# PSUM banks for the turns of queries and keys in a two-layer flow backbone

## The chip, the cores and the metric

The kernel runs on one core of one Trainium2 chip. The metric is device time in microseconds, of whole executions; a profile of one execution is read beside it. The engines are named as in the profile: PE (TensorE matmuls; PEld is its weight load), ACT (ScalarE), DVE (VectorE), POOL (GpSimd) and SP (SyncE, which issues most of the transfers).

## What is computed

Two post-norm layers run over 128 context tokens and 256 latent tokens together (384 tokens of width 1024, all in float32). What matters of a layer is its front:

```
shift, scale, gate, ... = silu(cond) @ w_mod + b_mod      # six rows of 1024
h   = x * (1 + scale) + shift
p   = h @ w_in                                            # 3456 columns for three groups of heads
        neighbourhood attention   q k v    6 heads x 64
        retention                 q k v g  6 heads x 64   (scores, states over chunks of 128, swish gate)
        differential attention    q k v    4 heads x 64   (queries and keys of latent tokens rotated)
y   = concat(heads) @ w_out ; x = LN(alpha * x + gate * y)
x   = LN(alpha * x + gate2 * hier_moe(...))               # 32 experts, two chosen for each token
```

Behind the front stands a stage of 16 pairs of experts, whose weights (3 MB an expert) are streamed from HBM.

## The kernel before

PSUM is one tensor of eight banks of 512 float32 columns (`ps`, L538). Each engine has a program of its own, and semaphores order them. The order of the front is written out by `front_order()` (L231): a list of numbered jobs and steps that PE, ACT and DVE all walk in the same order, each doing its part. A job is a group of PE instructions that fills one bank, and a drain, by ACT or DVE, that copies the bank to SBUF. Kinds of job:

- `xT` turns the input, `pN` projects with tokens on the partitions (L1119), `pT` projects with columns on the partitions (L1112: eight chunks, 16 matmuls in the profile, 384 tokens wide).
- `ck`, `cdk`, `nkc`, `dqT`, `dkT` and `rkT` are transposes (L1139). `dqT` and `dkT` turn the rotated queries and keys of differential attention, two blocks each, three tiles a block (three transposes); `rkT` turns the retention keys, three blocks of three.
- `mod` is a chunk of a modulation product (L1050), eight to a block; block 1 goes to bank 7 and block 2 to bank 6.

All jobs except `xT` and `mod` take banks 6 and 7 in turn (L241), and their drains go to ACT and DVE in turn unless one is named. Ahead of each job PE waits (`bank_free`, L1040) for the drain of the last job that had the same bank (`before_in_bank`, L319). So of four transposing jobs in a row in two banks, the third waits for the drain of the first.

Between the jobs stand the steps of attention (`att`, 21 units: scores L1215 and L1208, transposes of the probabilities, products with values). The scores of the first unit wait for the drains of all four `dqT` and `dkT` (L1200), and write banks 0 to 3. After the last unit come `pT` 9 and 10 (retention queries), in the first layer the modulation products of the next layer (`early`, bank 5), then `rkT` 0 to 2, in the first layer the small products `columns` (L1084), `pT` 11 (the last block of retention queries, the last transposed projection), and then the `mod` jobs, between which the retention steps stand: `states` (L1145, writes banks 0 and 1, L1152), `scores` (L1156, banks 0 to 3) and `out`.

SP issues the weight loads in one fixed order (L975 on); ahead of each it waits until the buffer that the load takes is released, which for projection and modulation weights is the count of jobs that PE has finished (L788), later the products with `w_out` (L1308) and the experts' products.

Lines that the prediction's steps touch: L241, L275, L300 and L302 (banks), L1040 (PE's wait for a bank), L1139 (transposes), L1112 (transposed projection), L1050 (modulation), L1084 (small products), L1145 to L1154 (states), L1200 and L1215 (first scores), L1380 (products with the first experts' rows), L1793 (ACT's drain), L2023 (DVE's drain).

Of the kernel before, what the change touches and what calls it, by code (L numbers as in the profile page):

```python
# [82 lines left out]
U_RET, U_RQ, U_RQ2 = SPLIT + 1, SPLIT + 5, SPLIT + 6  # L83
# [147 lines left out]
def front_order():  # L231


    jobs, drains, banks, order = [], [], [], []
    plain = []

    def job(kind, what, where, to=None):
        jobs.append((kind, what, where))
        plain.append(0)
        drains.append(to or ("act", "dve")[len(plain) % 2])  # L240
        banks.append(6 + (len(plain) - 1) % 2)  # L241
        order.append(("job", len(jobs) - 1))

    def turn(t):

        for b in range(2):
            jobs.append(("xT", t, b))
            drains.append("dve" if (t, b) == (2, 1) else "act")
            banks.append(4 + b)
            order.append(("job", len(jobs) - 1))  # L250

    def mod(b, ch):
        jobs.append(("mod", b, ch))
        drains.append("act" if ch == CH - 1 else None)
        banks.append(8 - b)
        order.append(("job", len(jobs) - 1))

    def wide(u, t, to=None):
        job("pN", u, t, to)

    turn(0)
    for t in range(TILES):
        for u in range(3):
            wide(u, t, "act")
            if u == 1:
                if t + 1 < TILES:
                    turn(t + 1)
                if t:
                    order.append(("rope", t))
    job("ck", 0, None, "act")  # L270
    job("cdk", 0, None, "act")
    order.append(("lambda", 0))
    job("pT", 0, 3, "act")
    for n, (kind, b) in enumerate((("dqT", 0), ("dqT", 1), ("dkT", 0), ("dkT", 1))):
        job(kind, b, None, ("dve", "act")[n % 2])  # L275
    beside = [("pT", cb, 3 + cb // 2) for cb in range(1, 6)]
    beside += [("pN", u, t) for u in (6, 7) for t in range(TILES)] + [("nkc", 0, None)]
    assert len(beside) == N_DIFF
    beside += [("pN", u, t) for u in range(U_RET, U_RQ) for t in range(TILES)]
    each = [1] * N_DIFF + [2] * 3 + [1] * 6  # L280
    assert len(beside) == sum(each) and len(each) == N_ATT
    extra = {N_DIFF + 2: ("dmom", 0), N_DIFF + 3: ("tables", 0), N_DIFF + 4: ("tables", 1), N_DIFF + 5: ("tables", 2),
             N_DIFF + 6: ("tables", 3)}
    for u in range(N_ATT + 2):
        order.append(("att", u))
        if u in extra:
            order.append(extra[u])
        if u < N_ATT:
            for x in beside[:each[u]]:
                job(*x)  # L290
            beside = beside[each[u]:]
        else:
            job("pT", 9 + u - N_ATT, U_RQ)
            if u == N_ATT:
                order.append(("kx", 0))
        if u in EARLY_AFTER:
            order.append(("early", EARLY_AFTER[u]))
    late = [(b, ch) for b in range(1, MOD_BLOCKS) for ch in range(CH)]
    for b in range(3):
        job("rkT", b, None, "act")  # L300
    order.append(("columns", 0))
    job("pT", 11, U_RQ2)  # L302
    order.append(("swish", 0))
    for n, step in ((4, ("states", 0)), (2, ("scores", 0)), (2, ("scores", 1)), (0, ("out", 0)), (3, ("scores", 2)),
                    (0, ("out", 1)), (3, ("out", 2)), (len(late), None)):
        for x in late[:n]:
            mod(*x)
        late = late[n:]
        if step:
            order.append(step)  # L310
    return jobs, drains, banks, order


JOBS, DRAIN, BANK, FRONT = front_order()
DRAINED = {e: [sum(d == e for d in DRAIN[:n + 1]) for n in range(len(JOBS))] for e in ("act", "dve")}
JOB_NO = {k: n for n, k in enumerate(JOBS)}
# [148 lines left out]
def build(nc, x_prompt, x_sample, c, cache_na_k, cache_na_v, state_ret, cache_diff_k, cache_diff_v, c_ctx,  # L465
# [12 lines left out]
    with ExitStack() as ctx:  # L478
# [64 lines left out]
        def at(base, *dims):  # L543
            n = math.prod(dims)
            v = arena[:, base:base + n]
            if len(dims) == 2:
                return v.rearrange("p (a b) -> p a b", a=dims[0])
            if len(dims) == 3:
                return v.rearrange("p (a b c) -> p a b c", a=dims[0], b=dims[1])
            return v  # L550
# [3 lines left out]
        rqT, rkT = at(RQT, 3, TOKENS), at(RKT, 3, TOKENS)  # L554
# [270 lines left out]
        def wait_drained(eng, l, *whose):  # L825

            for e, done in (("act", job_act), ("dve", job_dve)):
                own = [DRAINED[e][j] for j in whose if DRAIN[j] == e]
                if own:
                    eng.wait_ge(done.sem, done.at(l, max(own)))  # L830
# [205 lines left out]
        def _(pe):  # L1036
# [105 lines left out]
            def half(h):  # L1142
                return slice(64 * (h % 2), 64 * (h % 2) + 64)

            def ret_states(l):  # L1145

                pe.wait_ge(kx_ready.sem, kx_ready.at(l, 1))
                pe.wait_ge(exp_done.sem, exp_done.at(l, N_ATT))
                for i, t in enumerate((1, 2, 0, 0)):
                    for h in range(RET_HEADS):  # L1150
                        col = (i % 2) * 3 * HD + (h // 2) * HD
                        mm = pe.matmul(ps[half(h), i // 2, col:col + HD], kx[:, i, h * HD:(h + 1) * HD],  # L1152
                                       pn[:, t, C_RV + h * HD:C_RV + (h + 1) * HD], start=True, stop=True)
                mm.then_inc(state_ready.sem, 1)  # L1154
# [496 lines left out]
            for l in range(DEPTH):  # L1651
                pe.wait_ge(row_copied.sem, row_copied.at(l, 2 * (0)))
                for kind, i in FRONT[2:] if l else FRONT:
                    if l == 0 and kind == "job" and i == JOB_NO["pN", 0, 0]:
                        early_columns(0)
                        keep_clock(512)
                    if kind == "job":
                        front_job(l, i)
                    elif kind == "att":
                        if N_DIFF <= i < N_ATT or i < N_DIFF and i % 2 == 0:  # L1660
                            scores(l, i)
                        if N_DIFF + 1 < i <= N_ATT:
                            probs_T(l, i - 1)
                        if i >= 2:
                            values(l, i - 2)
                        if 1 <= i <= N_DIFF + 1:
                            probs_T(l, i - 1)
                    elif kind == "early":
                        if l + 1 < DEPTH:
                            early_mods(l + 1, *i)  # L1670
                    elif kind == "columns":
                        if l + 1 < DEPTH:
                            early_columns(l + 1)
                    elif kind == "states":
                        ret_states(l)
                    elif kind == "scores":
                        ret_scores(l, i)
                    elif kind == "out":
                        ret_out(l, i)
# [1210 lines left out]
```

## Time and profile before

| | us |
|---|---|
| median of 3 runs | 1089.81 |
| lowest and highest run | 1088.01 and 1091.3 |
| the profiled execution, its own time | 1089.13 |
| span of the profiled execution | 1087.3 |
| PE busy in the span | 1038.8 |

The span runs from the first to the last instruction that the profile has; the time of an execution holds some 2 us more around it. In the timeline, a row is a run of instructions of one line: start, length from the first start to the last end, engine, line, operation, output and input, their number, and in brackets the idle time ahead of it with what ended that. Matmuls overlap, so one may start before the row ahead of it has ended.

### The profile page before, as it was taken

The numbers are of one execution on the slowest core, as the hardware profiler recorded it, in microseconds if no ns is written. First come the engines' busy times: TensorE is split into PE (matmuls) and PEld (weight loads), VectorE is DVE, ScalarE is ACT, GpSimd is POOL, SyncE is SP. The second block draws the span as 40 slices with busy tenths as digits, with TensorE's granted clock in tenths as the row PEclk, the third lists the DMA queues.
The fourth block names the chain that finished last, engine by engine and source line by source line (L and its number), as shares of the span: only waits on it lengthen the run. The fifth ranks groups of instructions, "written<-read, shape, count | busy, mean of one in ns | idle before, by whom it ended". The sixth has DMA issues, their size and how long they took to land.

```text
span 1087.3 us, 16556 instructions
## 1 busy us (share of the span) xinstructions
PE 1038.8 (96%) x6604; PEld 688.9 (63%) x6605; DVE 418.3 (38%) x1010; ACT 233.1 (21%) x562; POOL 184.4 (17%) x190
## 2 busy tenths in 40 slices
PE   8999999999999999989989999999999999998885
PEld 2766877547866665546548577774787666655542
DVE  0033446225875221121164344542586622112117
ACT  0322325120021111111233233432001211111123
POOL 0123402005011111111111200200501121111112
PEclk9999999999999999999999999999998999999998
DMA  8995942698989999999979922226897999999993
GB/s 353 285 289 112 335 165 93 250 377 292 387 351 387 418 419 418 418 417 417 403 271 278 321 79 78 92 89 232 285 423 307 366 419 420 418 417 420 418 381 161
DMA packets 101682, 338.63 MB, mean 311 GB/s; under 512 B 20220, under 2 KB 61260, under 8 KB 69476
## 3 DMA queue, kind: packets, MB, share of 16 engines
q1 hardware_dynamic: 87456, 309.31, 73.8%
q0 software_dynamic: 13280, 25.08, 7.2%
q10 hardware_dynamic: 868, 3.15, 0.7%
q8 instruction: 54, 0.88, 0.3%
q14 instruction: 24, 0.20, 0.1%
HBM read 333.60 MB, written 28.25 MB: 333 GB/s over the span
## 4 chain that ended last, share of the span: by engine, by line
PE 77%; DMA 13%; SPq 5%; DVE 2%; ACT 1%; issue 1%; DVEq 0%; ACTq 0%
PE ps L1119 18%; PE ps L1446 14%; PE ps L1112 9%; PE ps L1469 7%; SPq L959 5%; PE ps L1308 5%; PE ps L1050 4%; DMA ring<-in_exp_w_down 3%; PE ps L1300 3%; DMA ring<-in_exp_w_up 3%; DMA bias<-in_exp_w_down 3%; DMA arena<-in_exp_w_up 3%; PE ps L1415 2%; DMA ring<-in_w_mod 2%; PE ps L1407 2%; PE ps L1380 1%
## 5 line engine op out<-in xcount | busy, mean ns | idle before, releaser
L1119 PE MATMUL ps<-ring,arena 128*128 128x256 f32 x864 | 195.7, 383 | 1.2 <-ACT arena L1788 1.2
L1446 PE MATMUL ps<-ring,arena 128*64 128x256 f32 x1264 | 180.5, 381 | 4.5 <-DMA ring<-in_exp_w_up 3.0
L1119 PEld LDWEIGHTS ps<-ring,arena 128*128 128x128 f32 x864 | 162.7, 192 | 25.6 <-issue 4.8
L1446 PEld LDWEIGHTS ps<-ring,arena 128*64 128x64 f32 x1264 | 111.5, 137 | 50.7 <-issue 7.0
L1112 PE MATMUL ps<-arena,ring 128*128 128x384 f32 x288 | 96.9, 490 | 0.2 <-ACT arena L1793 0.2
L1446 PE MATMUL ps<-arena 128*64 128x256 f32 x528 | 90.9, 381 | 0.1
L1469 PE MATMUL ps<-ring,arena 128*64 128x512 f32 x304 | 83.3, 620 | 6.4 <-DMA ring<-in_exp_w_down 4.9
L2736 POOL DMA_INDIRECT arena<-token_rows,arena x30 | 30.9, 1029 | 289.8 <-PE ps L1415 215.4
L2430 DVE TENSOR_TENSOR arena<-arena,ps 128x256 f32<-128x256 f32 x32 | 13.5, 421 | 172.9 <-ACT arena L1863 172.9
L1112 PEld LDWEIGHTS ps<-arena,ring 128*128 128x128 f32 x288 | 53.3, 190 | 36.0 <-issue 1.8
L2421 DVE COPY arena<-ps 128x512 f32<-128x512 f32 x32 | 22.1, 692 | 121.5 <-PE ps L1415 121.5
L1446 PEld LDWEIGHTS ps<-arena 128*64 128x64 f32 x528 | 54.7, 137 | 16.4 <-issue 1.2
L1793 ACT ACTIVATE arena<-ps 128x256 f32<-128x256 f32 (+1 forms) x62 | 25.9, 425 | 152.2 <-PE ps L1119 96.2
L1863 ACT ACTIVATE arena<-ps 128x256 f32<-128x256 f32 x32 | 12.3, 383 | 200.7 <-PE ps L1446 200.7
L1308 PE MATMUL ps<-ring,arena 128*128 128x256 f32 x240 | 53.9, 380 | 0.0
L1469 PEld LDWEIGHTS ps<-ring,arena 128*64 128x64 f32 x304 | 25.0, 142 | 45.5 <-issue 43.0
L1308 PEld LDWEIGHTS ps<-ring,arena 128*128 128x128 f32 x240 | 45.2, 190 | 5.8
L1050 PE MATMUL ps<-ring,cond 128*32 128x512 f32 x368 | 45.2, 599 | 3.7 <-DMA ring<-in_w_mod 2.5
L1415 PEld LDWEIGHTS ps<-kc,arena 128*128 128x128 f32 x256 | 31.1, 195 | 23.7 <-issue 23.1
L1469 PE MATMUL ps<-arena 128*64 128x512 f32 x104 | 43.5, 596 | 2.6 <-DMA bias<-in_exp_w_down 2.2
L1852 ACT ACTIVATE arena<-ps 128x512 f32<-128x512 f32 x32 | 19.1, 597 | 122.1 <-PE ps L1415 122.1
L2741 POOL DMA_INDIRECT expert_rows<-arena x30 | 31.2, 1042 | 67.8 <-DVE arena L2437 42.7
(326 smaller groups left out, 1464.9 us busy)
## 6 DMA issues: line engine op xcount, KB each, us to landing
ring<-in_w_mod SPq DMA_DIRECT2D x46, 1024.0 KB, 7.7
ring<-in_exp_w_gate SPq DMA_DIRECT2D x44, 1024.0 KB, 24.1
ring<-in_exp_w_down SPq DMA_DIRECT2D x39, 1024.0 KB, 24.9
ring<-in_exp_w_up SPq DMA_DIRECT2D x37, 1024.0 KB, 23.1
ring<-in_w_in SPq DMA_DIRECT2D x24, 1024.0 KB, 12.3
arena<-in_exp_w_up SPq DMA_DIRECT2D x19, 1024.0 KB, 23.6
arena<-in_exp_w_gate SPq DMA_DIRECT2D x14, 1024.0 KB, 22.0
arena<-in_exp_w_down SPq DMA_DIRECT2D x13, 1024.0 KB, 28.6
```

Source lines behind the costliest of these rows:

```text
L959: sp.dma_start(dst, src).then_inc(ring_full[place].sem, 16)
L1050: mm = pe.matmul(ps[32 * g:32 * g + 32, bank, 0:512], cond[:, ch, :], weights[:, 512 * g:512 * g + 512], start=(ch == 0), stop=(ch == CH - 1))
L1112: mm = pe.matmul(out[:, 0:TOKENS], w[:, ch, :], hT[:, ch, :], start=(ch == 0), stop=(ch == CH - 1))
L1119: mm = pe.matmul(out[:, 0:w], hT[:, ch, where * P:(where + 1) * P], unit(l, name)[:, ch, 0:w], start=(ch == 0), stop=(ch == CH - 1))
L1300: pe.matmul(ps[:, 2 * t + u // 2, (u % 2) * UCOL:(u % 2 + 1) * UCOL], mixed(ch, t), unit(l, name)[:, ch, :], start=(ch == 0 and u % 2 == 0 ...
L1308: mm = pe.matmul(ps[:, 2 * t + u // 2, (u % 2) * UCOL:(u % 2 + 1) * UCOL], mixed(ch, t), unit(l, ("wout", u))[:, ch, :], start=False, stop ...
L1415: mm = pe.transpose(ps[:, bank, k * P:(k + 1) * P], src[:, 4 * b + k::CH], ident)
L1446: mm = pe.matmul(ps[64 * w:64 * w + 64, i % 2, kind * FF:(kind + 1) * FF], xgT[:, ch, w * SLOTS:(w + 1) * SLOTS], weights[:, ch * FF:(ch + ...
L1469: mm = pe.matmul(ps[64 * w:64 * w + 64, 5 + n, :], hidT[i % 2][:, j, 64 * w:64 * w + 64], weights[:, j * D + n * 512:j * D + (n + 1) * 512 ...
L1793: act.activation(dst, job_view(j, n, dst), ACT.Copy, scale=RET_SCALE if kind == "rkT" else 1.0)\
L2736: pool.indirect_dma_start(xr[i % 2], None, h2d, bass.IndirectOffsetOnAxis(ap=idxu[:, 2 * i + 1:2 * i + 2], axis=0), bounds_check=TOKENS, o ...
L2741: pool.indirect_dma_start(rows, bass.IndirectOffsetOnAxis(ap=idxu[:, 2 * i:2 * i + 1], axis=0), result_rows(i), None, bounds_check=ROWS - ...
```

## The change

Three groups of jobs get banks of their own, and one wait is added. `job` takes a bank; where none is given, the alternation of 6 and 7 goes on as if the job had taken its turn, so all other jobs keep their banks and drains.

- `dqT` 0, `dqT` 1, `dkT` 0 and `dkT` 1 go to banks 0, 1, 2 and 3 (before: 6, 7, 6, 7).
- `rkT` 0, 1 and 2 go to banks 3, 1 and 7 (before: 6, 7, 6).
- `pT` 11 goes to bank 6 (before: 7). The first `mod` job behind it has bank 7, as before.
- The state products, which write banks 0 and 1, wait for the drain of `rkT` 1.

```diff
--- before.py
+++ after.py
@@ -234,11 +234,11 @@
     jobs, drains, banks, order = [], [], [], []
     plain = []
 
-    def job(kind, what, where, to=None):
+    def job(kind, what, where, to=None, bank=None):
         jobs.append((kind, what, where))
         plain.append(0)
         drains.append(to or ("act", "dve")[len(plain) % 2])
-        banks.append(6 + (len(plain) - 1) % 2)
+        banks.append(6 + (len(plain) - 1) % 2 if bank is None else bank)
         order.append(("job", len(jobs) - 1))
 
     def turn(t):
@@ -272,7 +272,7 @@
     order.append(("lambda", 0))
     job("pT", 0, 3, "act")
     for n, (kind, b) in enumerate((("dqT", 0), ("dqT", 1), ("dkT", 0), ("dkT", 1))):
-        job(kind, b, None, ("dve", "act")[n % 2])
+        job(kind, b, None, ("dve", "act")[n % 2], n)
     beside = [("pT", cb, 3 + cb // 2) for cb in range(1, 6)]
     beside += [("pN", u, t) for u in (6, 7) for t in range(TILES)] + [("nkc", 0, None)]
     assert len(beside) == N_DIFF
@@ -297,9 +297,9 @@
             order.append(("early", EARLY_AFTER[u]))
     late = [(b, ch) for b in range(1, MOD_BLOCKS) for ch in range(CH)]
     for b in range(3):
-        job("rkT", b, None, "act")
+        job("rkT", b, None, "act", (3, 1, 7)[b])
     order.append(("columns", 0))
-    job("pT", 11, U_RQ2)
+    job("pT", 11, U_RQ2, bank=6)
     order.append(("swish", 0))
     for n, step in ((4, ("states", 0)), (2, ("scores", 0)), (2, ("scores", 1)), (0, ("out", 0)), (3, ("scores", 2)),
                     (0, ("out", 1)), (3, ("out", 2)), (len(late), None)):
@@ -1146,6 +1146,7 @@
 
                 pe.wait_ge(kx_ready.sem, kx_ready.at(l, 1))
                 pe.wait_ge(exp_done.sem, exp_done.at(l, N_ATT))
+                wait_drained(pe, l, JOB_NO["rkT", 1, None])
                 for i, t in enumerate((1, 2, 0, 0)):
                     for h in range(RET_HEADS):
                         col = (i % 2) * 3 * HD + (h // 2) * HD
```

## Rows read from the trace of the kernel before

**Rows 1.** page, engines over the span, and the span in 40 equal slices
```profile
PE 1038.8 (96%) x6604; PEld 688.9 (63%) x6605; DVE 418.3 (38%) x1010; ACT 233.1 (21%) x562; POOL 184.4 (17%) x190
...
PE   8999999999999999989989999999999999998885
...
DMA  8995942698989999999979922226897999999993
```

**Rows 2.** waits of PE over the whole span; total us, times, longest us
```profile
PE ps L1139 <- ACT arena L1793: 1.5, 6, 0.3
```

**Rows 3.** timeline, turns of rotated queries and keys, first layer; start, length
```profile
74.00 0.49 PE L1139 MATMUL ps<-kc,arena 128*128 128x128 f32 x3
...
74.20 0.49 ACT L1793 ACTIVATE arena<-ps 128x384 f32<-128x384 f32 x1 [3.52 <-PE ps L1112]
...
74.74 0.95 PE L1139 MATMUL ps<-kc,arena 128*128 128x128 f32 x6 [0.25 <-ACT arena L1793]
...
75.87 0.55 PE L1139 MATMUL ps<-kc,arena 128*128 128x128 f32 x3 [0.18 <-ACT arena L1793]
...
76.45 0.49 ACT L1793 ACTIVATE arena<-ps 128x384 f32<-128x384 f32 x1 [0.64 <-PE ps L1139]
...
77.00 0.93 PE L1215 MATMUL ps<-arena 32*128 32x384 f32 x8 [0.58 <-ACT arena L1793]
```

**Rows 4.** the same stretch of the second layer
```profile
602.96 0.49 PE L1139 MATMUL ps<-kc,arena 128*128 128x128 f32 x3
...
605.96 0.93 PE L1215 MATMUL ps<-arena 32*128 32x384 f32 x8 [0.58 <-ACT arena L1793]
```

**Rows 5.** timeline, retention keys and after, first layer
```profile
212.28 5.43 PE L1112 MATMUL ps<-arena,ring 128*128 128x384 f32 x16
...
217.64 2.78 PE L1050 MATMUL ps<-ring,cond 128*32 128x512 f32 x24
...
220.35 0.88 PE L1139 MATMUL ps<-kc,arena 128*128 128x128 f32 x6
...
220.98 0.87 ACT L1793 ACTIVATE arena<-ps 128x384 f32<-128x384 f32 x2
...
221.52 0.55 PE L1139 MATMUL ps<-kc,arena 128*128 128x128 f32 x3 [0.29 <-ACT arena L1793]
...
221.90 0.96 PE L1084 MATMUL ps<-kc,arena 128*128 128x8 f32 x8
...
222.71 5.41 PE L1112 MATMUL ps<-arena,ring 128*128 128x384 f32 x16
...
228.70 1.06 PE L1050 MATMUL ps<-ring,cond 128*32 128x512 f32 x8 [0.58 <-ACT arena L1793]
...
233.43 1.62 PE L1152 MATMUL ps<-arena 128*64 128x64 f32 x48
```

**Rows 6.** the same stretch of the second layer
```profile
740.64 0.49 PE L1139 MATMUL ps<-kc,arena 128*128 128x128 f32 x3
...
741.44 0.93 PE L1139 MATMUL ps<-kc,arena 128*128 128x128 f32 x6 [0.31 <-ACT arena L1793]
...
742.57 5.43 PE L1112 MATMUL ps<-arena,ring 128*128 128x384 f32 x16 [0.20 <-ACT arena L1793]
...
748.58 1.06 PE L1050 MATMUL ps<-ring,cond 128*32 128x512 f32 x8 [0.58 <-ACT arena L1793]
```

**Rows 7.** windows; length, busy by engine, granted clock, DMA share, GB/s
```profile
64.00:78.00 14.00, 12.84 (x60) 8.38 (x59) 4.05 (x11) 4.54 (x9) 2.47 (x3) 1.00 1.04 265
...
300.00:304.00 4.00, 4.00 (x24) 3.57 (x23) 2.61 (x5) 0.15 (x1) 0.63 (x1) 1.00 0.46 84
...
312.00:316.00 4.00, 4.00 (x18) 2.45 (x18) 3.16 (x14) 0.00 (x0) 0.95 (x1) 0.67 1.01 422
...
345.00:450.00 105.00, 105.00 (x802) 63.64 (x804) 23.96 (x65) 15.90 (x35) 16.84 (x17) 1.00 1.02 418
```

**Rows 8.** one line of the kernel, L1380; duration ns min/median/max
```profile
L1380 PE MATMUL ps<-arena x24: 592/634/1202, 306.8 to 840.4; 128*128 128x512 f32 x24
```

## Prediction

> **What bounds the kernel now.** I read the page first: TensorE (PE) is busy for 96% of the span, and its slices show 9 nearly throughout [rows 1]. The same page shows the DMA engines at 9 for long stretches, so two things have to be settled: which of them sets the end, and whether PE waits anywhere that this change touches. The list of PE's waits then shows that its transposes (L1139) waited six times for a ScalarE (ACT) copy, 1.5 us in all [rows 2]. That list counts from the end of the last matmul, and a matmul's end overlaps the start of the next where nothing waits, so it undercounts. The timeline is therefore what I price from, start to start.
>
> In the first layer the twelve transposes of rotated queries and keys stand as three, six and three, with a wait for an ACT copy before the second and third lot; the last ends at 76.42 (75.87 + 0.55), its copy runs from 76.45, and the scores start at 77.00 [rows 3]. The second layer repeats it: 3.00 us from the first transpose to the scores, both times [rows 3, 4]. The retention keys stand as six and three in the first layer and three and six in the second, and behind them the last transposed projection (L1112) is followed by a modulation product (L1050) that starts only 0.58 us after it ended, behind an ACT copy [rows 5, 6]. PE waits for a bank here, not for data: the first transposes of each lot start unhindered.
>
> **The change part by part.** No instruction is added or taken away on PE, ACT or DVE, and no transfer is moved in any queue: PSUM bank numbers change, and with them which drain PE waits for. SP's releases count the same jobs as before, only earlier; POOL's queue is passed by nothing.
>
> *Queries and keys into banks 0 to 3.* None of the four then has a predecessor to wait for, apart from copies long done. What does an unbroken run of twelve cost? Six in one lot took 0.88 (first layer, retention keys) [rows 5], three took 0.49 to 0.55 [rows 3, 5], so three further transposes cost 0.33 to 0.46, that is 0.11 to 0.15 each; I take 0.13. Twelve are 0.88 + 6 x 0.13 = 1.66, and end at 75.66 instead of 76.42: a gain of 0.76, with bounds of 0.57 (0.95 + 6 x 0.15) and 0.88 (0.88 + 6 x 0.11). The 0.58 from the last transpose to the scores stays, since the last copy still has to be made; ACT is not late for it, as it has three copies of 0.49 to make in these 1.7 us, and DVE the other two. What is late next is the scores' own copy, as now.
>
> For the step from one transpose to the next the Trainium skill, page "TensorE: Matmul & The Clock Gate", section "Back-to-back issue gap", has about 81 ns a matmul of 128 columns sustained; by that estimate the two runs would be shorter by 0.5 and 0.4 us, and the whole forecast 1.9 us lower (1083.9), but the lots of this trace show 0.11 or more, and I stay with them.
>
> *Retention keys into banks 3, 1 and 7.* First layer: nine in one run are 0.88 + 3 x 0.13 = 1.27, from 220.35 to 221.62, against an end at 222.07 (221.52 + 0.55): 0.45, bounds 0.35 and 0.54; the small products of L1084 and the projection behind them come forward by as much [rows 5]. Second layer: from 740.64 the nine end at 741.91, and the projection, which may start 0.04 before that by the pattern of 217.64 against 217.71 (212.28 + 5.43), starts at 741.87 instead of 742.57 [rows 5, 6]: 0.70, bounds 0.55 and 0.85.
>
> *Last projection into bank 6.* The modulation product behind it goes to bank 7, whose last user is now the third retention key, copied more than 5 us earlier. The wait of 0.58 goes, and where nothing waits L1050 starts 0.07 before L1112's end [rows 5]: 0.65, bounds 0.58 and 0.65, in both layers [rows 5, 6]. What is late next is nothing before the state products.
>
> *The added wait.* The state products (L1152) now wait for the copy of the second retention key, as they write bank 1. They start at 233.43, that copy is done by 221.85 (220.98 + 0.87) [rows 5]: hidden by over 11 us, of which some 2 go as PE comes forward. Behind it on PE would queue the modulation products and the retention scores; VectorE (DVE) waits for it to add up the states. If that cover were gone it would cost one ACT copy, about 0.5. I take nothing.
>
> *Does it reach the end?* The expert stage runs at 418 GB/s with a DMA share of 1.02 [rows 7], so its end is set by when its loads start. But just before, at 300 to 304, the share is 0.46 with 84 GB/s [rows 7]: SP waits there for PE to release buffers, and has nothing queued. Loads that are released earlier by what PE gains start earlier by the same. So I pass all of it on.
>
> Sum: first layer 0.76 + 0.45 + 0.65 = 1.86; second 0.76 + 0.70 + 0.65 = 2.11; together 3.97, with bounds of 3.2 (0.57 + 0.35 + 0.58, and 0.57 + 0.55 + 0.58) and 4.45. The profiled execution took 1089.13, of which 1087.3 is the span; 3.97 less makes 1085.2. The median of the three runs is 0.68 above that execution, and the forecast, from the median, is 1085.8.
>
> **The rivals.** *The loads hide it.* If the start of the expert loads goes by an earlier backlog and not by PE, neither layer gains: 1089.8. For it speaks the 418 GB/s; against it the hole at 300 to 304 [rows 7].
>
> *The attention stage gives the first gain back.* If ACT and DVE set the pace from 77 us on, twice 0.76 is lost and 2.45 stays: 1087.4. For it: every scores product waits for a chain on both. Against it: PE's slices stay at 9 there, and DVE is busy 38% and ACT 21% of the span [rows 1].
>
> *The clock falls behind the turns, slower.* One matmul form shows both levels: 634 ns at the median and 1202 at most [rows 8], and the granted clock at 312 to 316 was 0.67, between 1.2 and 2.4 GHz [rows 7]. If PE were put at the lower level at the start of attention for as long as the next projection (5.43 as in [rows 5]), that one would take twice as long: +5.4 a layer, +10.8 less 3.97 in all, 1096.6. It decides from about 4 us at the lower level in each layer on, where the loss is as large as the gain. Against it: the stretch 64 to 78, with all its waits, was granted 1.00 [rows 7], and the change makes waits shorter. The Trainium skill, page "TensorE: Matmul & The Clock Gate", section "A second HAM failure mode: psum-queue depth-cycling", tells of a kernel that cycled through banks and idled between its groups until the clock went to and fro; by that rule this stage, cycling through two banks now, should show it, and the trace does not agree.
>
> That the change does not do what it says would need data, not banks, to be late; the first lots rule that out.
>
> **How the numbers follow.** Main case 0.74, loads 0.11, attention 0.09, clock 0.06. About 0.3% (3.3 us) is what a measurement of this kernel can tell, as the runs lie from 1088.01 to 1091.3. The main case gains 3.2 to 4.45, with about 1 us of scatter on top: it passes 3.3 about 8 times in 10. So faster 0.60; same 0.35 (the rest of the main case, loads, attention); slower 0.05. The range from 1083.8 (4.45 gives 1085.4, less 1.6 of scatter) to 1088.6 (attention and 1.2 of scatter) leaves out the case of the loads and that of the clock.
>
> **What would show it.** In the changed profile twelve transposes stand in one lot of about 1.66 and the scores start some 2.2 after the first one; nine stand in one lot; L1050 starts within 0.1 of L1112's end; PE's waits for ACT at L1139 and L1050 are gone; L1152 waits for nothing; the hole before the expert loads and the last loads' landing come forward by about 1.9 in the first layer and 4.0 in the second. Wrong it is if the lots stay broken, if a later wait on PE grows by what was gained, or if the last loads land when they did.

## The result, and the profile after

The change made the kernel faster by more than was predicted: 1081.9 us at the median of 7 runs (1079.12 to 1084.79), beside 1088.12 for the kernel before in 7 runs of the same comparison (1085.29 to 1091.3). The ratio is 0.9941, with a 95% interval of 0.9924 to 0.9958. The forecast was 1085.8 with a range of 1083.8 to 1088.6, so the time lies below the range. The profiled execution took 1084.1, of which 1082.2 is the span (1089.13 and 1087.3 before). Of the later comparisons, four executions of 1346.94 to 4516.01 us are left out of the ratios and of the fit at the end, but not of the medians.

From the page of the changed kernel, the engines over the span; [rows 1] has the same line of before:

```profile
PE 1034.9 (96%) x6604; PEld 686.5 (63%) x6605; DVE 422.4 (39%) x1010; ACT 232.9 (22%) x562; POOL 184.5 (17%) x190
```

The counts of instructions are the same, and PE is busy for 96% of the span as before. The list of PE's waits (us in total, times, longest) no longer has the row of [rows 2], nor waits of L1050 and L1112 for ACT's drain. Of the matmuls' waits for drains in the stretches that the change touches one is left, that of the first scores (L1216 here, L1215 before):

```profile
PE ps L1216 <- ACT arena L1794: 1.2, 2, 0.6
```

The timeline of the changed kernel shows the stretches themselves (start, length, engine, line; in brackets the idle time ahead and what ended it). These rows answer to [rows 3 to 6]:

```profile
74.98 1.47 PE L1139 MATMUL ps<-kc,arena 128*128 128x128 f32 x12
...
75.83 0.49 ACT L1794 ACTIVATE arena<-ps 128x384 f32<-128x384 f32 x1 [0.16 <-PE ps L1139]
76.49 0.49 ACT L1794 ACTIVATE arena<-ps 128x384 f32<-128x384 f32 x1 [0.16 <-PE ps L1139]
...
77.03 0.93 PE L1216 MATMUL ps<-arena 32*128 32x384 f32 x8 [0.58 <-ACT arena L1794]
...
220.74 1.20 PE L1139 MATMUL ps<-kc,arena 128*128 128x128 f32 x9
222.59 5.41 PE L1112 MATMUL ps<-arena,ring 128*128 128x384 f32 x16
227.92 1.06 PE L1050 MATMUL ps<-ring,cond 128*32 128x512 f32 x8
...
232.65 1.56 PE L1153 MATMUL ps<-arena 128*64 128x64 f32 x46
...
302.63 0.33 SPq L959 DMA_DIRECT2D ring<-in_exp_w_up  x1
...
601.60 1.47 PE L1139 MATMUL ps<-kc,arena 128*128 128x128 f32 x12
603.65 0.93 PE L1216 MATMUL ps<-arena 32*128 32x384 f32 x8 [0.58 <-ACT arena L1794]
...
738.33 1.35 PE L1139 MATMUL ps<-kc,arena 128*128 128x128 f32 x9
...
739.13 0.31 PEld L1139 LDWEIGHTS ps<-kc,arena 128*128 128x128 f32 x3 [0.22 <-ACT arena L1794]
...
739.52 5.33 PE L1112 MATMUL ps<-arena,ring 128*128 128x384 f32 x16
744.77 1.06 PE L1050 MATMUL ps<-ring,cond 128*32 128x512 f32 x8
```

The twelve turns of queries and keys are one lot, and so are the nine of retention keys; the projection and the modulation product follow without a bracket. One wait is left that the matmuls do not show. In the second layer the weight load of the last three retention keys waits for ACT: their bank 7 was last filled by `pT` 10, which stands just ahead of the keys there, and ACT's copy of it starts only at 738.59. The nine take 1.35 there, and 1.20 in the first layer, where the modulation products stand in between. Read from start to start, as [rows 3 to 6] were:

| | before | after | gain | predicted |
|---|---|---|---|---|
| first turn to scores, first layer | 74.00 to 77.00 | 74.98 to 77.03 | 0.95 | 0.76 |
| the same, second layer | 602.96 to 605.96 | 601.60 to 603.65 | 0.95 | 0.76 |
| first retention key to L1112, first layer | 220.35 to 222.71 | 220.74 to 222.59 | 0.51 | 0.45 |
| the same, second layer | 740.64 to 742.57 | 738.33 to 739.52 | 0.74 | 0.70 |
| L1112 to L1050, first layer | 222.71 to 228.70 | 222.59 to 227.92 | 0.66 | 0.65 |
| the same, second layer | 742.57 to 748.58 | 739.52 to 744.77 | 0.76 | 0.65 |
| sum | | | 4.57 | 3.97 |

The two spans differ by 5.1, though, and the medians by 6.2. The rest is not in the stretches that were changed. The windows show part of it (length, busy time by engine, granted clock, DMA share, GB/s). First two of the changed kernel:

```profile
20.00:24.00 4.00, 4.00 (x27) 1.10 (x26) 0.00 (x0) 0.00 (x0) 0.00 (x0) 0.60 1.00 418
...
312.00:316.00 4.00, 3.43 (x15) 1.73 (x14) 3.12 (x15) 0.00 (x0) 0.95 (x1) 1.00 1.01 425
```

and of the kernel before, beside the window of 312 to 316 in [rows 7], where the clock was 0.67:

```profile
20.00:24.00 4.00, 4.00 (x32) 1.22 (x28) 0.00 (x0) 0.00 (x0) 0.00 (x0) 1.00 1.02 424
...
832.00:836.00 4.00, 4.00 (x16) 2.97 (x16) 2.87 (x13) 0.00 (x0) 0.95 (x1) 0.53 1.01 422
```

In the changed kernel's execution PE ran for a while at the lower of the two levels of 1.2 and 2.4 GHz at 20 us, where the other did not, and at the upper level at 312 us, where the other did not. The first goes with a first turn that starts 0.98 later (74.98 against 74.00), ahead of anything that was changed: up to 40 us the windows of the changed kernel miss 3.3 us of full speed and those of the other 1.7, and two later profiles that miss none there (e1, and the kernel before again) start their turns at 72.22 and 72.37. What the second is worth is read from the chain that ended last (start, length, line), at the products with the first experts' rows, which stand at both ends of the routing stage. The changed kernel:

```profile
306.19 1.79 PE ps L1381 x4
316.22 1.98 PE ps L1381 x4
823.03 1.80 PE ps L1381 x4
829.55 3.27 PE ps L1381 x4
833.90 1.98 PE ps L1381 x4
```

The kernel before, where the line is L1380:

```profile
306.96 1.79 PE ps L1380 x4
313.49 3.49 PE ps L1380 x4
317.94 1.98 PE ps L1380 x4
826.84 1.79 PE ps L1380 x4
834.27 3.57 PE ps L1380 x4
839.13 1.83 PE ps L1380 x4
```

The routing stage took 10.03 and 10.87 in the two layers after, and 10.98 and 12.29 before: 0.95 and 1.42 less, 2.37 together. So the 5.1 between the spans is 4.57 from the stretches, plus 2.37 from the clock in the routing stages, less 0.98 from the clock at the start, less some 0.9 elsewhere, of which 0.36 lies in the attention stage (first scores to first retention key, 143.71 here and 143.35 before). Whether those 2.37 belong to the change was the question for the experiments.

### The profile page after: what moved, and what is told of

The parts are those of the page before. It is cut to its first block, busy times and chain, and to the rows that moved or that the text cites. A ratio compares the mean times of both kernels' runs of the same rounds, so it can differ in the third digit from the quotient of the medians.

```text
span 1082.2 us, 16556 instructions
## 1 busy us (share of the span) xinstructions
PE 1034.9 (96%) x6604; PEld 686.5 (63%) x6605; DVE 422.4 (39%) x1010; ACT 232.9 (22%) x562; POOL 184.5 (17%) x190
## 4 chain that ended last, share of the span: by engine, by line
PE 78%; DMA 12%; SPq 5%; DVE 3%; ACT 1%; issue 1%; DVEq 0%; ACTq 0%
PE ps L1119 17%; PE ps L1447 14%; PE ps L1112 9%; PE ps L1470 7%; DMA ring<-in_exp_w_up 6%; DMA arena<-in_exp_w_up 5%; SPq L959 5%; PE ps L1309 5%; PE ps L1050 4%; PE ps L1301 3%; PE ps L1416 2%; PE ps L1408 2%; DMA ring<-in_w_mod 1%; PE ps L1264 1%; PE ps L1257 1%; PE ps L1233 1%
## 5 line engine op out<-in xcount | busy, mean ns | idle before, releaser
L1112 PE MATMUL ps<-arena,ring 128*128 128x384 f32 x288 | 96.8, 489 | 0.0
L1470 PE MATMUL ps<-ring,arena 128*64 128x512 f32 x304 | 79.9, 596 | 6.8 <-DMA ring<-in_exp_w_down 5.2
L1112 PEld LDWEIGHTS ps<-arena,ring 128*128 128x128 f32 x288 | 53.3, 190 | 35.6 <-issue 1.8
L1050 PE MATMUL ps<-ring,cond 128*32 128x512 f32 x368 | 45.8, 605 | 1.6 <-DMA ring<-in_w_mod 1.4
```

Of the source, the lines that this page charges most:

```text
L1050: mm = pe.matmul(ps[32 * g:32 * g + 32, bank, 0:512], cond[:, ch, :], weights[:, 512 * g:512 * g + 512], start=(ch == 0), stop=(ch == CH - 1))
L1112: mm = pe.matmul(out[:, 0:TOKENS], w[:, ch, :], hT[:, ch, :], start=(ch == 0), stop=(ch == CH - 1))
L1470: mm = pe.matmul(ps[64 * w:64 * w + 64, 5 + n, :], hidT[i % 2][:, j, 64 * w:64 * w + 64], weights[:, j * D + n * 512:j * D + (n + 1) * 512 ...
```

## The experiments

Three theories stood against each other. *Start to start* (A): the change is worth what the six start-to-start distances are shorter by, and no more; each part can be priced alone. *The clock by the change* (B): shorter waits also keep the granted clock up, here or in the routing stage, and what goes beyond 4.6 us is the change's doing. *Chance* (C): where the clock falls differs between executions of one and the same kernel, and the excess of the first comparison is luck.

**The changed kernel again, and the change in two halves.** One comparison had the changed kernel anew (no edit), the turns of queries and keys alone (e1), the rest alone (e2), and only the retention keys in banks of their own, so that the last projection and the modulation product still wait (e3).

> The changed kernel once more. Theory A, the stalls: the two profiles, read start to start, show PE 0.95 us earlier at the turns of queries and keys in each layer, 0.51 and 0.74 at the retention keys, 0.66 and 0.76 at the modulation product behind the last projection, 4.57 in all, and all of it reaches the end: 4.6 us less than before (ratio 0.9958). Theory B, the clock: on top of that the change keeps PE's clock from falling in the stage where the experts are chosen, so the routing stage of both layers is shorter by 1 to 1.4 us in every execution: 6.5 to 7 us less (ratio 0.9937). Theory C, chance: the stretches at the lower level come and go between executions of either kernel, and the difference over many runs is A's. B would show in the profile as no stretch at the lower level, or one fewer, between 300 and 320 and between 825 and 840; under A and C that differs from run to run.

Measured: 1083.21 at the median, ratio 0.9952 (0.9939 to 0.9966), against a kernel before at 1088.02. That is 4.8 between the medians, and 5.2 by the ratio.

```diff
 # e1, against the changed kernel
-        job("rkT", b, None, "act", (3, 1, 7)[b])
+        job("rkT", b, None, "act")
-    job("pT", 11, U_RQ2, bank=6)
+    job("pT", 11, U_RQ2)
-                wait_drained(pe, l, JOB_NO["rkT", 1, None])
```

> Only the turns of rotated queries and keys go to banks 0 to 3. Theory A: 12 transposes in one lot, 2.05 us from the first to the scores instead of 3.00, in both layers: 1.9 us less than before, nothing else moved. Theory B: 1.9 and one low stretch fewer in a routing stage, 3 to 4 us less. If the attention stage gave the first gain back, the time would be that of before.

Measured: 1085.57, ratio 0.9977 (0.9967 to 0.9988), 2.5 less than before.

```diff
 # e2, against the changed kernel
-        job(kind, b, None, ("dve", "act")[n % 2], n)
+        job(kind, b, None, ("dve", "act")[n % 2])
```

> Only the turns of retention keys go to banks 3, 1 and 7 and the last projection to bank 6, with the added wait. Theory A: 0.51 and 0.74 at the keys, 0.66 and 0.76 behind the projection: 2.7 us less than before. Theory B: 2.7 and a low stretch fewer in a routing stage, 4 to 5 us less. The added wait costs nothing under either: the state products show no wait.

Measured: 1084.57, ratio 0.9970 (0.9958 to 0.9982), 3.3 less.

```diff
 # e3, against the kernel before (`job` takes a bank as in the change)
-        job("rkT", b, None, "act")
+        job("rkT", b, None, "act", (3, 1, 6)[b])
+                wait_drained(pe, l, JOB_NO["rkT", 1, None])
```

> Only the turns of retention keys are moved, to banks 3, 1 and 6; the last projection stays in bank 7, so the modulation product behind it waits for its drain as before. Theory A: 0.51 and 0.74, 1.25 us less than before, and the 0.58 us ahead of the modulation product stays in both layers. Theory B: 2 to 3 us less. Taken from the run with both parts moved, it leaves 1.4 us for the last projection alone.

Measured: 1085.28, ratio 0.9981 (0.9967 to 0.9994), 2.1 less. Its timeline shows what it left in place, the wait behind the last projection, and then the retention keys of its second layer:

```profile
228.64 1.06 PE L1050 MATMUL ps<-ring,cond 128*32 128x512 f32 x8 [0.58 <-ACT arena L1794]
...
740.50 1.15 PE L1139 MATMUL ps<-kc,arena 128*128 128x128 f32 x9
741.48 5.33 PE L1112 MATMUL ps<-arena,ring 128*128 128x384 f32 x16
```

Here the third block of keys has bank 6, whose last user was copied earlier. The nine take 1.15 instead of 1.35, and the projection starts 0.98 behind the first key instead of 1.19. So the wait for the copy of `pT` 10 costs the changed kernel 0.21 in its second layer, and bank 7 was not the best choice for the third block. Read from its own trace, e3 gains 1.56: 0.51 and 0.95 at the keys, and 0.10 from the projection to the modulation product of the second layer (5.91 for 6.01).

What follows: the excess of the first comparison shrank (6.2 between the medians there, 4.8 here), the interval reaches down to 3.7, and all four intervals hold what A says. The two halves make 5.8 by themselves and 5.2 together, no more than their intervals allow. The intervals of the halves are wide, though, and reach into what B says of them (e1: 1.3 to 3.6, where B says 3 to 4). This leaves C, and a small B.

**Making the waits longer.** If the clock follows the waits, then longer waits in the same place must bring it down. All four turning jobs in one bank make each wait for the drain of the one ahead of it:

```diff
 # e4, against the kernel before (`job` takes a bank as in the change)
-        job(kind, b, None, ("dve", "act")[n % 2])
+        job(kind, b, None, ("dve", "act")[n % 2], 6)
```

> The kernel before with all four turns of queries and keys in bank 6, so that each lot of three waits for the drain of the lot ahead of it: the stall is made longer, nothing else. Theory A, the stalls pass whole to the end: the second lot starts some 75.14 instead of 74.74 on the first layer's clock of before (0.56 of VectorE's copy after 74.49), the third 76.26, the fourth 77.45, and the scores 78.58 instead of 77.00: 1.6 us more in each layer, 3.2 us more than before. If the expert loads or the attention stage took such shifts up, the time would be that of before.

Measured: 1096.5, ratio 1.0076 (1.0057 to 1.0094): 8.3 slower than the kernel before, with a mean granted clock of 0.985 over its runs where the kernel before has 0.990. The timeline has the four lots of the first layer:

```profile
72.55 0.49 PE L1139 MATMUL ps<-kc,arena 128*128 128x128 f32 x3
73.69 0.55 PE L1139 MATMUL ps<-kc,arena 128*128 128x128 f32 x3 [0.65 <-DVE arena L2023]
74.82 0.55 PE L1139 MATMUL ps<-kc,arena 128*128 128x128 f32 x3 [0.58 <-ACT arena L1793]
76.02 0.55 PE L1139 MATMUL ps<-kc,arena 128*128 128x128 f32 x3 [0.65 <-DVE arena L2023]
77.15 1.66 PE L1215 MATMUL ps<-arena 32*128 32x384 f32 x8 [0.58 <-ACT arena L1793]
```

From the first turn to the scores it is 4.60, against 3.00 in the kernel before: 1.6 more in each layer, 3.2 in all, as A priced it. But the eight products of the scores took 1.66 where they took 0.93 [rows 3], and the windows show the granted clock behind the turns of both layers:

```profile
76.00:80.00 4.00, 3.40 (x13) 1.66 (x14) 1.10 (x2) 0.49 (x1) 0.00 (x0) 0.60 0.98 290
80.00:84.00 4.00, 4.00 (x8) 2.17 (x7) 1.08 (x4) 1.23 (x4) 2.45 (x3) 0.55 1.04 333
...
612.00:616.00 4.00, 3.42 (x14) 1.50 (x13) 1.13 (x2) 0.76 (x2) 0.00 (x0) 0.59 1.12 272
```

The clock missing in these three windows is 4 x (0.40 + 0.45 + 0.41) = 5.0 us of full speed, and 8.3 - 3.2 leaves 5.1. That is the mechanism of the slower rival, made by waits that are longer than those of the kernel before. To tell the idle PE from the later start, the same waits were filled in part with a product of 256 columns that nobody reads (its output is thrown away; the same holds for the larger fill of e7 further down):

```diff
 # e8, against e4
+                if kind == "dkT" or (kind, what) == ("dqT", 1):
+                    fill(0, 1, 256)
 ...
+                        if i == 0:
+                            fill(0, 1, 256)
```

> The kernel with all four turns of queries and keys in bank 6, which waits 1.6 us more in each layer than the one before and took 5 us more on top, with two stretches of its profile at the lower level of the clock (76 to 83 and 612 to 616), behind the first and the second layer's turns. Here PE computes a product of 256 columns, thrown away, ahead of the second, third and fourth turn and of the first scores, 0.38 us each, inside the waits of 0.58 to 0.65. If the idle PE brought the clock down, the stretches behind the turns go and the time is 3.2 us more than before (ratio 1.003). If something else did, they stay and so do the 8 us (1.0076).

Measured: 1090.26, ratio 1.0031 (1.0014 to 1.0049): 3.4 slower, at a mean clock of 0.990. It is faster than e4 by 6.2 between the medians and by 4.9 between the ratios. From its timeline the first turn and the scores, still 4.60 apart:

```profile
72.08 0.49 PE L1141 MATMUL ps<-kc,arena 128*128 128x128 f32 x3
...
76.68 0.93 PE L1217 MATMUL ps<-arena 32*128 32x384 f32 x8
```

and from its windows the stretch behind them, with the clock at 1.00 where e4 had 0.60 and 0.55:

```profile
76.00:80.00 4.00, 3.85 (x19) 1.98 (x19) 1.13 (x2) 1.64 (x5) 2.07 (x3) 1.00 1.07 355
80.00:84.00 4.00, 4.00 (x16) 2.46 (x15) 2.06 (x5) 0.58 (x2) 0.39 (x1) 1.00 1.17 330
```

So in e4 the clock fell behind four idle times of 0.58 to 0.65 within 4.6 us, and in e8, with these times filled, it did not. The waits of the kernel before, two of 0.25 and 0.18 and one of 0.58 within 3.00 us, did not: the clock there was 1.00 [rows 7].

**The last projection's bank alone.** It was moved to bank 3, with everything else as before, so that PE waits neither ahead of it nor behind it:

```diff
 # e5, against the kernel before (`job` takes a bank as in the change)
-    job("pT", 11, U_RQ2)
+    job("pT", 11, U_RQ2, bank=3)
```

> Only the last transposed projection is moved, to bank 3, and the turns of retention keys stay in 6, 7 and 6. Theory A: the modulation product behind it starts 0.07 us before its end in both layers, 0.65 to 0.76 less each, and in the second layer the 0.20 us ahead of the projection goes too: 1.5 us less than before. Theory B, the clock: 1.5 and a low stretch fewer.

Measured: 1085.78, ratio 0.9982 (0.9970 to 0.9995), 2.0 less. Its trace gives 1.76: L1112 to L1050 takes 5.34 in the first layer and 5.26 in the second, instead of 5.99 and 6.01, and the first retention key to L1112 1.57 in the second layer, instead of 1.93. By its trace, one bank number is worth over a third of the change.

**More of the same.** If A holds, the wait ahead of the first scores has the same price. Here the projection `pT` 0 is moved behind the turns, to cover their last drain, and the two jobs ahead of the turns get banks 4 and 5:

```diff
 # e6, against the changed kernel
-    job("ck", 0, None, "act")
-    job("cdk", 0, None, "act")
+    job("ck", 0, None, "act", 4)
+    job("cdk", 0, None, "act", 5)
-    job("pT", 0, 3, "act")
     for n, (kind, b) in enumerate((("dqT", 0), ("dqT", 1), ("dkT", 0), ("dkT", 1))):
         job(kind, b, None, ("dve", "act")[n % 2], n)
+    job("pT", 0, 3, "act")
```

> The changed kernel with two more steps of the same kind: the turns of the cached keys go to banks 4 and 5 (they wait 0.39 and 0.23 us on the weight load for drains now), and the first transposed projection stands behind the turns of queries and keys instead of ahead of them, so that the drain of the last turn, 0.58 us of idle PE ahead of the first scores, runs beside it. Theory A: 0.5 and 0.65 us less in each layer, 2.3 us less than the changed kernel and 6.9 less than before (ratio 0.9937). Against it: ScalarE loads a table for the lambdas, 1.28 us, just where the turns would now wait to be copied; that copy has the 5.4 us of the projection to end in.

Measured: 1079.96, ratio 0.9930 (0.9913 to 0.9947), 7.6 less than before and faster than both kernels. Its timeline has no bracket left from the small turns to the scores:

```profile
66.10 0.71 PE L1139 MATMUL ps<-kc,small 128*128 128x128 f32 x5
66.65 1.47 PE L1139 MATMUL ps<-kc,arena 128*128 128x128 f32 x12
67.96 5.33 PE L1112 MATMUL ps<-arena,ring 128*128 128x384 f32 x16
73.21 0.93 PE L1216 MATMUL ps<-arena 32*128 32x384 f32 x8
```

From the first of the small turns (L1139 with `small`) to the scores it takes 7.11 in both layers, where the changed kernel takes 8.39 (68.64 to 77.03, and 595.26 to 603.65). That is 1.28 less a layer, and by the distances 7.1 less than the kernel before in all.

**The clock of the routing stage.** There PE idles while the tokens are sorted, and the kernel already puts products of 512 columns there that nobody reads. If the 2.37 us came from idle PE there, one more of them should hold the clock:

```diff
 # e7, against the changed kernel
-                fill(FILL_BANK, 1, 512)
+                fill(FILL_BANK, 2, 512)
```

> The changed kernel with one more filling product of 512 columns on PE where it waits 0.7 us in the routing stage, in both layers. Theory C, the clock falls there by chance in some executions and not in others, and it costs about 0.9 us for a stretch of 3.4 and 2.3 us for one of 6.8: if the product keeps the clock up, the mean granted clock rises by 0.003 or so and the time falls by up to 1.5 us against the changed kernel; if it does not, clock and time stay, or the time rises by the part of its 0.6 us that the wait does not cover.

Measured: 1084.37, ratio 0.9961 (0.9946 to 0.9976), and a mean clock of 0.9904, within 0.0002 of that of the changed kernel's second comparison (0.9902) and below that of its first (0.9920). In its profile the clock fell to 0.69 and 0.50 in the windows from 828 to 836. The fill did not raise the clock by the 0.003 that was hoped for, and what does hold it in that stage stays open.

**Two profiles of one kernel.** Last, the kernel before was looked at once more, with nothing changed but the execution:

> The kernel before once more, for a second profile of it. Theory C, chance: the stretches at the lower level in the routing stages differ from those of the first profile (one of 3.4 us in the first layer, 6.8 in the second), and the time of these stages with them: 10.0 us from the first product with the first experts' rows to the third without a low stretch, 10.9 with one of 3.4, 12.3 with 6.8. Theory B, the clock by the kernel: one stretch in the first layer and two in the second, as in the first profile.

Measured: 1085.63, 3.5 less than its first profile. The chain at the same products:

```profile
305.33 1.79 PE ps L1380 x4
315.36 1.98 PE ps L1380 x4
824.45 1.79 PE ps L1380 x4
834.47 1.98 PE ps L1380 x4
```

The same kernel took 10.03 and 10.02 for its two routing stages this time, 10.98 and 12.29 the first time, and the clock fell to 0.57 in the window of 320 to 324, where it had been 0.67 in that of 312 to 316. The second profile of the changed kernel, from the first of the experiments, has the opposite:

```profile
304.38 1.80 PE ps L1381 x4
315.05 1.92 PE ps L1381 x4
821.61 1.79 PE ps L1381 x4
833.92 1.96 PE ps L1381 x4
```

It took 10.67 and 12.31, some 2 us more than in its first profile. So either kernel runs these stages with and without the loss. The 2.37 us by which the first two profiles differ there are no gain of the change. It is C.

**All executions together.** Each execution comes with its mean granted clock. Over the 144 executions that have a clock on record and are not left out, fitted with one constant for each kernel and one common slope, the time falls by 0.58 us for each 0.001 of mean clock. At equal clock, against the kernel before (with 95% bounds):

| | predicted by A | at equal clock | by the ratio |
|---|---|---|---|
| changed kernel, first comparison | -4.6 | -4.7 ± 0.8 | -6.4 |
| changed kernel, second | -4.6 | -4.6 ± 0.9 | -5.2 |
| queries and keys alone (e1) | -1.9 | -2.1 ± 0.6 | -2.5 |
| retention keys and last projection (e2) | -2.7 | -2.4 ± 0.6 | -3.3 |
| retention keys alone (e3) | -1.25 | -1.6 ± 0.6 | -2.1 |
| last projection alone (e5) | -1.5 | -1.6 ± 0.6 | -2.0 |
| with the first scores' wait gone too (e6) | -6.9 | -7.7 ± 0.8 | -7.6 |
| changed kernel with one more fill (e7) | -4.6 | -3.7 ± 0.8 | -4.2 |
| turns in one bank (e4) | +3.2 | +5.8 ± 0.9 | +8.3 |
| turns in one bank, waits filled (e8) | +3.2 | +3.1 ± 0.6 | +3.4 |

At equal clock the first comparison's 6.4 becomes 4.7, close to the 4.57 of the timeline; the two halves add up to 4.5. Two things limit this table. Whatever the change did by way of the clock would be taken out with it. And one slope does not fit every stretch: e4 keeps 2.6 more than its waits, as the clock missing behind its turns, 5.0, was paid whole (5.1) and the slope takes off only about half of it.

## Why the prediction missed

*What bounds the kernel, and how waits are read.* Both held. The list of waits has 1.5 us at L1139 [rows 2], L1050 waited 0.58 twice and L1112 0.20 once [rows 5, 6], 2.9 together; start to start the gain was 4.57.

*Queries and keys, 0.76 a layer.* The mechanism was right, and the size was off: 0.95 in both layers, outside the bounds of 0.57 to 0.88. The term that failed is the step of one transpose, 0.13. In the changed kernel ACT's copies of the second and the fourth lot start at 75.83 and 76.49, each as soon as its lot is done: six transposes take 0.66 in the unbroken run, 0.11 each. With that step the forecast would have been 0.88; the other 0.07 lies in the first six, which took an estimated 0.81 (1.47 - 0.66) and not the 0.88 of [rows 5]. The forecast's step was the difference of a lot of six and one of three, and the lots of three differ among themselves by 0.06 (0.49 and 0.55); only the longer one gave 0.11. Why short lots take longer for each transpose no run here shows. The Trainium skill, page "TensorE: Matmul & The Clock Gate", section "Back-to-back issue gap", has about 81 ns a matmul of 128 columns sustained, by which these six would have taken an estimated 0.49; the trace's 0.66 lies between that and the forecast's 0.78.

*Retention keys, 0.45 and 0.70.* Measured 0.51 and 0.74, within the bounds, but in the second layer not for the reason given. In the first layer the nine took 1.20 instead of 1.27, by the shorter step. In the second they took 1.35: the prediction has nine in one run and puts no wait there, and the third block waited for the copy of `pT` 10 in bank 7, 0.21 by the comparison with e3. What made up for it is the projection, which started 0.16 before the modelled end of the nine (739.52 against 738.33 + 1.35), where the prediction has 0.04. Its own pattern gives 0.07 there, not 0.04 (217.64 against 217.71). The bounds of 0.35 and 0.54 do not follow from its steps either: counted as for the twelve they are 0.32 and 0.51, so the first layer's 0.51 lies at their end.

*Last projection, 0.65 in both layers.* Measured 0.66 and 0.76. In the second layer the projection follows the turns directly and without a wait, and from its start to the next product's takes 5.25, not 5.36 (5.43 - 0.07).

*The added wait, nothing.* Right: L1153 starts without a wait, 4.73 after the first modulation product both before (228.70 to 233.43) and after (227.92 to 232.65).

*Does it reach the end?* Yes. SP's next load after the hole was issued at 302.63, where the kernel before has

```profile
303.40 0.33 SPq L959 DMA_DIRECT2D ring<-in_exp_w_up  x1
```

That is 0.77 sooner in an execution that was 0.98 late at the turns: 1.75 of the first layer's 2.12. The missing 0.37 was lost in the attention stage of this profile. The second profile of the changed kernel has 143.37 from the first scores to the first retention key, as the kernel before (143.35), and this load 2.57 sooner with turns that are 0.48 early: 2.09 of the 2.12. In e3, where nothing ahead of that stage was changed, it took 143.84. So the loss also comes in an execution whose turns are as before, and stays away in one whose turns are changed. In the second layer the same load was issued at 819.48 instead of 823.28, 3.80 sooner where 4.0 was forecast, and the last load at 1024.58 instead of 1029.72. The halves' times and e6 say the same: what PE gains arrives.

*The rivals.* "The loads hide it" fell by the time itself. "The attention stage gives the first gain back" fell by e1, which would then have gained nothing and gained 2.1 to 2.5. "The clock falls behind the turns" did not happen in the changed kernel, but its mechanism is real: e4 shows it, with a price of 5 us for two layers. What stood ahead of it there was four idle times of 0.58 to 0.65 in 4.6 us; the kernel before has three of 0.18 to 0.58 in 3.00, the changed kernel one of 0.58. The Trainium skill, same page, section "A second HAM failure mode: psum-queue depth-cycling", tells of a PE that idles between groups, cycling through banks, until the clock goes to and fro; the trace of e4 agrees as to the idle times (clock 0.55 to 0.60 behind them), though it stays in one bank and the clock falls once a layer; that of the kernel before, which cycles through two banks, does not agree (1.00).

*How the numbers followed: the step that put the time outside the range.* This is the step that failed: the sum starts from the median of three runs as if it were the kernel's time, and the low end of the range leaves 1.6 for all scatter. The measured 1081.9 lies 3.9 below the forecast. Of that, 0.6 is the undersized terms (4.57 for 3.97). Another 1.7 is the base: the median of three runs, 1089.81, was taken as the kernel's time, and seven runs of the comparison had 1088.12. Of the last 1.6 most goes with the clock of the first comparison, which is chance as far as these runs show: its runs of the changed kernel had a mean granted clock of 0.9920 against 0.9899 over all runs of the kernel before, and at 0.58 us for 0.001 (the slope above) that is 1.2 of the 1.6. With 1088.12 as the base, the highest gain and the 1.6 of scatter the range would have ended at 1082.1, still above the time; it counted the clock only as a way to lose. But [rows 7] already showed the clock at 0.67 at 312 to 316, and [rows 8] one line at two speeds, so the profile of before was itself an execution with a loss that another execution need not have. A range that took the three runs as a sample and the clock's chance on both sides would have held the time. With the lowest of the three runs, and the two windows taken with the result in hand, its low end is 1088.0 - 4.45 - 4 x 0.33 (the window at 312) - 4 x 0.47 (the window at 832) = 1080.4.

What stays open: the changed kernel's mean clock, over both comparisons, was 0.9912, and the kernel before's 0.9899. By the slope the difference is worth 0.8 us. Single executions scatter by several times as much, and whether a small part of it is the change's doing these runs can't settle.

## What to carry to other kernels

Price a wait for a bank from start to start in the timeline, not from the list of waits, and take the step of one instruction from the longest unbroken lot that the trace has, or from the difference of two lots long enough that their ends don't matter. Before a forecast of under 1%, look in the windows for stretches at the lower clock and ask whether another execution would have them too; they belong into the range on both sides, and the base is a sample like the result. Where several small turns stand in a row and banks are free, give each a bank of its own and put a long product behind the last one, as in e6. Look up who filled each bank last, in every layer, and look at the weight loads too: the wait for `pT` 10 shows there and not at the matmuls.

## What was not expected of the hardware

- The granted clock falls at different places in different executions of one kernel. The second profile of the kernel before took 10.03 and 10.02 for the routing stages without a loss, where the first had 0.53 and 0.67 in windows of 4 us. Some places recur: the window of 312 to 316 had 0.67, 0.67 and 0.64 in the first profile of the kernel before, in e3 and in e5, and 0.65 in the second of the changed kernel.
- Idle PE can cost twice: the longer waits of e4, four of 0.58 to 0.65 us in each layer, cost 3.2 us more than those of the kernel before by themselves and some 5 us by the clock behind them, and throwaway products in the idle time gave those 5 us back (e8).
- A lower clock is not paid in full everywhere: 0.001 of mean clock is 1.09 us of an execution of 1088 us, and over all executions the time moved by 0.58. Behind the turns of e4 it was paid in full, 5.1 for 5.0.
